# The first embedding projection of a float32 block kernel is computed at the very beginning and kept in SBUF

### Which function is being tuned?

```python
def first_block(x, p, ...):
    for i in range(2):
        x = x + 0.5 * swiglu(rms_norm(x, ln_ffn1[i]), ffn1_w_gu[i], ffn1_w_down[i])   # "ffn0", "ffn2"
        h = rms_norm(x, ln_mix[i])
        x = x + (even_mixer if i % 2 == 0 else odd_mixer)(h, ...)                      # "even", "odd"
        x = x + 0.5 * swiglu(rms_norm(x, ln_ffn2[i]), ffn2_w_gu[i], ffn2_w_down[i])   # "ffn1", "ffn3"
        gate = jax.nn.sigmoid(rms_norm(x, ln_ple[i]) @ ple_w_gate[i])
        x = x + gate * (p[i] @ ple_w_in[i])                                            # "ple0", "ple1"
    return x        # then second_block: a mixer of three branches ("second") and an MLP ("mlp")
```

### What does the change do?

The two weight units of ple0's embedding projection move to the front of the weight stream (units 0 and 1), and p[0] is loaded first of all, by the queue that loads the weights. The loads of the parameters and of x (now in two halves) follow those of units 0 and 1. TensorE opens with 24 matmuls on a tile of ones that nobody reads (`warmed`), then computes the projection (`first_embedding`); VectorE copies its four pairs of tiles from PSUM to `embedded` in SBUF between its other work for the first stage. ple0 begins with the gate units: the first two go through `early_units`, which multiplies both by the high part of `h` before it asks for the low part. What the gate is multiplied by is read from `embedded`. ple1 stays as it was.

```diff
 UNITS_OF = {"ffn": 3 * FJ, "ple": 10, "eve": 22 + 5 + 8, "odd": 17 + 8, "sec": 2 + 96 + 8, "mlp": 2 * FJ2}
 
 
+FIRST_IN, AHEAD, WARM = "ple0", 2, 24
+
+
 class Steps:
 
 
 ...
     MUL, ADD, SUB, MAXOP, MINOP = ALU.mult, ALU.add, ALU.subtract, ALU.max, ALU.min
     par_off, par_n = offsets(PARAMS)
     con_off, con_n = offsets(CONSTS)
-    unit_base, total_units = {}, 0
+    unit_base, total_units = {}, AHEAD
     for s in stages:
-        unit_base[s] = total_units
-        total_units += UNITS_OF[s[:3]]
+        if s == FIRST_IN:
+            unit_base[s] = total_units - AHEAD
+        else:
+            unit_base[s] = total_units
+        total_units = unit_base[s] + UNITS_OF[s[:3]]
 
     ctx = ExitStack()
     with ctx:
 ...
 
         arrived = [sem(f"weights_in_{s}") for s in range(RING)]
         s_hi, s_lo, s_prod = sem("hi_ready"), sem("lo_ready"), sem("products_done")
-        s_first, s_const = sem("x_and_parameters_in"), sem("constants_in")
+        s_par, s_xin = sem("parameters_in"), [sem("x_first_half_in"), sem("x_second_half_in")]
+        s_const, s_more = sem("early_constants_in"), sem("late_constants_in")
+        s_pin_first = sem("first_p_in")
+        s_warm, s_emb, s_kept = sem("warming_operands_set"), sem("embedded_pairs_done"), sem("embedded_pairs_kept")
         s_out, s_pin = sem("out_stored"), sem("p_in")
         s_x = sem("x_ready")
         s_zero, s_spot = sem("mixer_tiles_zeroed"), sem("column_patterns_set")
 ...
 
         def late_act(act, n):
 
+            if n == 0:
+                act_split(act, 1)
             for p_ in range(3 if after_mixer(n) else 0, 4):
+                if n == 0 and p_ % 2 == 0:
+                    act.wait_ge(s_xin[p_ // 2], 16)
                 rounded_pair(act, n, p_)
                 if n == 0 and p_ % 2:
-                    act_split(act, p_ // 2)
-            act_split(act, unit_base[stages[n]] + 2)
-            if n == 0:
-                act.wait_ge(s_const, 16)
+                    act_split(act, AHEAD + p_ // 2)
+            if n:
+                act_split(act, unit_base[stages[n]] + 2)
             for half in range(2):
                 four = slice(4 * half, 4 * half + 4)
                 A.activation(whole[:, four, :], x[:, four, :], ACT.Square).then_inc(s_sq, 1)
+            if n == 0:
+                act_split(act, AHEAD + 2)
+                act.wait_ge(s_const, 16)
             A.activation(root_of[:, 2 * n:2 * n + 1], ones[:, 0:1], ACT.Sqrt)
             if stages[n] == "odd":
                 return
 ...
 
         def late_dve(dve, n):
 
+            if n == 0:
+                dve_split(dve, 1)
             for p_ in range(3 if after_mixer(n) else 0, 4):
-                if n == 0 and p_ % 2 == 0:
-                    dve_split(dve, p_ // 2)
+                if n == 0:
+                    if p_ % 2:
+                        dve.wait_ge(s_prod, nth(p_ // 2))
+                    else:
+                        dve.wait_ge(s_emb, p_ // 2 + 1)
+                    V.tensor_copy(embedded[:, pair_of(p_), :], ps[:, p_, :].rearrange("p (a t) -> p a t", a=2)).then_inc(s_kept, 1)
                 remainder_pair(dve, n, p_)
-            dve_split(dve, unit_base[stages[n]] + 2)
+                if n == 0 and p_ % 2:
+                    dve_split(dve, AHEAD + p_ // 2)
+            if n:
+                dve_split(dve, unit_base[stages[n]] + 2)
             dve.wait_ge(s_sq, sq_at[n] + 2)
             V.tensor_tensor(whole[:, 0:4, :], whole[:, 0:4, :], whole[:, 4:8, :], ADD).then_inc(s_fold, 1)
+            if n == 0:
+                dve_split(dve, AHEAD + 2)
             if stages[n] == "odd":
                 return
             dve_split(dve, unit_base[stages[n]] + 4)
 ...
             V.wait_ge(s_vc, vc.n)
             if own_norm[n]:
                 normed_dve(dve, n)
+
+        def warmed(pe):
+
+            pe.wait_ge(s_warm, 1)
+            for _ in range(WARM):
+                mm(ps[:, 6, 0:T], w_lo[:, RING - 1, 0:P], w_lo[:, RING - 1, P:P + T])
+
+        def first_embedding(pe):
+
+            pe.wait_ge(s_p, 1)
+            for u in range(AHEAD):
+                pe.wait_ge(s_lo, nth(u))
+                for m in range(4 * u, 4 * u + 4):
+                    for k in range(2):
+                        last = wmm(ps[:, m // 2, m % 2 * T:m % 2 * T + T], u, (m % 4) * 2 + k,
+                                   a_hi[:, 2 * k, :], a_lo[:, 2 * k, :], m % 2 == 0 and k == 0, k == 1)
+                    if m % 4 == 1:
+                        last.then_inc(s_emb, 1)
+                last.then_inc(s_prod, 1)
 
         def opening(pe, n, tiles):
 
 ...
                 V.tensor_tensor(a_lo[:, j % f_.bufs, :], o, f(a_hi[:, j % f_.bufs, :]), SUB).then_inc(s_act, 1)
                 dve_split(dve, f_.ahead(j) - (j == f_.n - 1), i)
             turns(dve, f_, "dve", body)
-            if then[:3] == "ple":
+            if then[:3] == "ple" and then != FIRST_IN:
                 ple_in_dve(dve, then)
             if not f_.gated:
                 return
 ...
 
         pin = arena[:, KT * T:KT * T + 2 * T].rearrange("p (a b) -> p a b", a=2)
 
+        embedded = arena[:, ARENA - 13 * T:ARENA - 5 * T].rearrange("p (a b) -> p a b", a=KT)
+
         def ple_in_dve(dve, s):
 
-            dve.wait_ge(s_pin, 16 * (n_ple[s] + 1))
-            if order[s]:
+            if s == FIRST_IN:
+                dve.wait_ge(s_pin_first, 16)
+            else:
+                dve.wait_ge(s_pin, 16 * n_ple[s])
+            if s != FIRST_IN:
                 before = ffns[stages[order[s] - 1]]
                 dve.wait_ge(s_prod, nth(before.down(before.n - 2)))
             cut(a_hi[:, 0:3:2, :], a_lo[:, 0:3:2, :], pin).then_inc(s_p, 1)
 ...
 
         def ple_pe(pe, s):
             base = 8 * n_ple[s]
-            for m in range(KT):
+            if s == FIRST_IN:
+                early_units(pe, order[s], tuple((unit_base[s] + 2 + m, 4 + m) for m in range(2)))
+                norm_pe(pe, order[s])
+            for m in range(2 if s == FIRST_IN else 0, KT):
                 if m >= 3:
                     pe.wait_ge(s_zs, base + m - 2)
                 linear(pe, unit_base[s] + 2 + m, ps[:, 4 + m % 3, 0:T], norm=None if m else order[s])
 ...
                 V.tensor_tensor(tg[:, m % 3, :], ps[:, 4 + m % 3, 0:T], rstd[:, :], MUL).then_inc(s_zs, 1)
                 dve_split(dve, unit_base[s] + 4 + m)
                 dve.wait_ge(s_gate, base + m + 1)
+                if s == FIRST_IN:
+                    dve.wait_ge(s_kept, 4)
                 V.tensor_tensor(ab[:, m % 3, :], sg[:, m % 3, :],
-                                ps[:, m // 2, m % 2 * T:m % 2 * T + T], MUL).then_inc(s_pw, 1)
+                                embedded[:, m, :] if s == FIRST_IN else ps[:, m // 2, m % 2 * T:m % 2 * T + T], MUL).then_inc(s_pw, 1)
                 dve.wait_ge(s_pw, base + m + 1)
                 last = V.tensor_tensor(x[:, m, :], x[:, m, :], ab[:, m % 3, :], ADD)
                 if m % 2:
 ...
             def load(s, u):
                 sp.dma_start(raw[:, s, :], a_w[u].rearrange("a p n -> (a p) n")
                              if not isinstance(u, int) else a_w[u]).then_inc(arrived[s], 16)
-            for dst, src in ((par[:, :], a_par), (x[:, :, :], a_x)):
-                sp.dma_start(dst, src).then_inc(s_first, 16)
             rounds, rest = total_units // RING, total_units % RING
+            sp.dma_start(pin, a_p[:, int(FIRST_IN[3]), :, :]).then_inc(s_pin_first, 16)
             load(0, 0)
             load(1, 1)
+            sp.dma_start(par[:, :], a_par).then_inc(s_par, 16)
+            for half in range(2):
+                four = slice(4 * half, 4 * half + 4)
+                sp.dma_start(x[:, four, :], a_x[:, four, :]).then_inc(s_xin[half], 16)
             early = slice(0, sum(n for _, n in CONSTS[:3]))
             late_ones = slice(early.stop, con_n)
             sp.dma_start(con[:, early], a_con[:, early]).then_inc(s_const, 16)
             load(2, 2)
-            sp.dma_start(con[:, late_ones], a_con[:, late_ones]).then_inc(s_const, 16)
+            sp.dma_start(con[:, late_ones], a_con[:, late_ones]).then_inc(s_more, 16)
             def turns_of(first, end):
 
                 with sp.Fori(first, end) as i:
 ...
                 last.then_inc(s_spot, 1)
                 pool.wait_ge(s_spot, 2 * i_ + 2)
             for s, n in n_ple.items():
-                if order[s] > 1:
-                    pool.wait_ge(s_x, 4 * (order[s] - 1))
+                if s == FIRST_IN:
+                    continue
+                pool.wait_ge(s_x, 4 * (order[s] - 1))
                 pool.dma_start(pin, a_p[:, int(s[3]), :, :]).then_inc(s_pin, 16)
             if "second" in stages:
                 mixers["second"][3](pool)
 ...
 
         @block.tensor
         def _(pe):
+            warmed(pe)
+            first_embedding(pe)
             for n, s in enumerate(stages):
                 if n == 1:
-                    pe.wait_ge(s_const, 16 * 2)
```

(24 more changed lines are left out.)

### What does the profiler show before the change?

The page is one execution under the profiler, slowest core; times in us unless marked ns, Lnnn a source line. Parts: engine busy times, 40 slices in busy tenths (PEclk is TensorE's granted clock), DMA queues, the critical chain, the costliest instruction groups (busy, mean ns, idle before and its releaser), DMA issues.

```text
span 1728.4 us, 37786 instructions
## 1 busy us (share of the span) xinstructions
PE 1671.3 (97%) x14502; PEld 1552.5 (90%) x14502; DVE 1290.1 (75%) x2137; ACT 995.3 (58%) x1562; POOL 5.9 (0%) x21
## 2 busy tenths in 40 slices
PE   7999999999999999999999999989999999899998
PEld 6999999898999989998988999989999998798887
DVE  6777877768777887776867777877887775567676
ACT  5545576445454665445555454678878875445544
POOL 0000000000000000000000000000000000000000
PEclk9999999999999999999999999999999999999999
DMA  6565543125556455554435656445555540145654
GB/s 232 190 192 183 171 134 121 52 88 175 191 186 193 160 170 187 190 182 160 142 106 172 188 189 192 161 162 180 183 183 183 173 157 4 51 148 182 193 186 144
DMA packets 75864, 278.21 MB, mean 161 GB/s; under 512 B 8432, under 2 KB 8688, under 8 KB 75248
## 3 DMA queue, kind: packets, MB, share of 16 engines
q1 hardware_dynamic: 75168, 273.54, 49.2%
q0 software_dynamic: 592, 3.15, 0.5%
HBM read 274.56 MB, written 2.10 MB: 160 GB/s over the span
## 4 chain that ended last, share of the span: by engine, by line
PE 83%; DVE 9%; ACT 6%; issue 2%; DMA 0%; DVEq 0%; SPq 0%; ACTq 0%
PE ps L484 81%; DVE w_lo L473 2%; ACT w_hi L465 2%; PE ps L2487 1%; DVE rstd L616 1%; DVE x L952 1%; DVE h L577 1%; DVE arena L920 0%; DVE arena L924 0%; DMA x<-x_t 0%; DVE arena L665 0%; ACT h L569 0%; DVE a_lo L940 0%; ACT arena L2149 0%; ACT L2812 0%
## 5 line engine op out<-in xcount | busy, mean ns | idle before, releaser
L484 PE MATMUL ps<-h,w_hi 128*128 128x256 f32 (+1 forms) x3380 | 721.5, 303 | 0.0
L473 DVE TENSOR_TENSOR w_lo<-raw,w_hi 128x1024 fp32r<-128x1024 f32 x514 | 621.3, 1214 | 82.8 <-ACT w_hi L465 63.5
L465 ACT ACTIVATE w_hi<-raw 128x1024 fp32r<-128x1024 f32 x514 | 538.7, 1050 | 220.5 <-PE ps L484 201.5
L484 PE MATMUL ps<-h,w_lo 128*128 128x256 f32 x2026 | 576.8, 285 | 23.1 <-DVE w_lo L473 15.8
L484 PEld LDWEIGHTS ps<-h,w_hi 128*128 128x128 f32 x3380 | 544.4, 189 | 26.5
L484 PEld LDWEIGHTS ps<-h,w_lo 128*128 128x128 f32 x2026 | 383.9, 190 | 30.1 <-DVE w_lo L473 14.7
L484 PE MATMUL ps<-h_of_feed_forward,w_hi 128*128 128x512 f32 (+1 forms) x1088 | 351.5, 374 | 0.0
L484 PE MATMUL ps<-h_of_feed_forward,w_lo 128*128 128x256 f32 x1000 | 278.5, 281 | 0.8 <-issue 0.6
L905 ACT ACTIVATE arena<-ps 128x256 f32<-128x256 f32 x208 | 79.3, 383 | 268.1 <-PE ps L484 268.1
L484 PEld LDWEIGHTS ps<-h_of_feed_forward,w_hi 128*128 128x128 f32 x1088 | 198.2, 188 | 36.4
L484 PE MATMUL ps<-a_hi,w_lo 128*128 128x256 f32 x776 | 217.9, 281 | 4.8 <-DVE a_lo L940 4.8
(11 more groups left out here) (370 smaller groups left out, 1442.2 us busy)
## 6 DMA issues: line engine op xcount, KB each, us to landing
raw<-weights SPq DMA_DIRECT2D x514, 512.0 KB, 3.4
con<-shape_constants SPq DMA_DIRECT2D x1, 1584.5 KB, 10.5
x<-x_t SPq DMA_DIRECT2D x1, 1024.0 KB, 5.1
stored<-x POOLq DMA_DIRECT2D x1, 1024.0 KB, 5.0
x<-stored POOLq DMA_DIRECT2D x1, 1024.0 KB, 7.9
out_t<-arena SPq DMA_DIRECT2D x4, 256.0 KB, 2.1
arena<-p_t POOLq DMA_DIRECT2D x2, 256.0 KB, 3.5
arena<-final_gain POOLq DMA_DIRECT2D x1, 512.0 KB, 4.5
```

What stands on the lines that cost most here:

```text
L465: A.activation(w_hi[:, u % RING, 0:n], raw[:, u % RING, 0:n], ACT.Copy).then_inc(s_hi, 1)
L473: V.tensor_tensor(w_lo[:, u % RING, 0:n], raw[:, u % RING, 0:n], f(w_hi[:, u % RING, 0:n]), SUB)\
L484: return TE.matmul(o, lhsT, rhs, start=start, stop=stop, skip_group_check=True)
```

### How fast was the old version?

| what | value |
|---|---|
| time, median of 3 runs | 1730.53 us (1728.02 to 1734.29) |
| profiled execution: its time / its span | 1730.39 us / 1728.4 us |
| TensorE busy | 1671.3 us (97% of the span) |
| VectorE / ScalarE busy | 1290.1 us (75%) / 995.3 us (58%) |
| share of the chain that ended last: TensorE, VectorE, ScalarE | 83%, 9%, 6% |
| one split of a weight unit: ScalarE `w_hi` / VectorE `w_lo` | 1050 ns / 1214 ns |
| the late constants, 1584.5 KB, one transfer, issue to landing | 10.5 us |
| x, 1024 KB, one transfer, issue to landing | 5.1 us |

### What happened to the run time?

The edit hardly moved the run time (+0.19%).

The changed kernel takes 1734.08 us (median; 1730.96 to 1736.23) against 1730.6 us before: a ratio of 1.0019, 95% interval 1.0012 to 1.0026, so 2.1 to 4.5 us slower. The profiled execution has a span of 1732.3 us against 1728.4 us.

The account below looks back on a forecast made before the run. TensorE was taken to set the pace only partly, waiting for VectorE at a stage's head. A gain of about 3.6 us in ple0 and a loss of about 4 us at the start sum to +0.4 us: 1731.0 us, range 1725.5 to 1736.5.

Parts of the forecast that it names:

- The gain in ple0: At ple0's head, removing 5.6 us of embedding matmuls gains about 3.6 us, kept to the end by back-to-back later gates.
- a new stall of almost 3 us before the fourth gate unit: In ple0, the fourth gate's split queues behind gating and scaling; the gate starts near 587.0 us instead of 590.56.
- The loss in the opening: At the kernel's start, late parameters, added splits and copies, and a queued feed-forward unit lose about 4 us, warm-up included.
- The low part of the second feed-forward unit: In the opening, this unit queues behind the late constants, and its w_lo comes near 18.6 us.
- the 5.4 us added behind it: In the opening, after that w_lo, half a unit pair, low parts and the norm's sum take 5.4 us, ending near 24.
- The parameters: At the start, ScalarE waits for them behind 1.25 MB, to about 6.6 us, then splits two units (2.1 us).
- the warm-up: At the kernel's start, the warm-up is included in the loss of about 4 us, without a size of its own.
- this queue: In the opening, the second feed-forward unit also queues behind the late constants; no separate size given.

### Why was the prediction right, and where it was too hopeful?

- **The outcome.** About 0.4 us slower was forecast, 1731.0 us in a range of 1725.5 to 1736.5, most likely within 0.3%. Measured: 1734.08 us, 0.19% slower (0.12 to 0.26). The shape was right: a gain in ple0 and a loss in the opening that outweighs it. The sum was some 3 us short of the measured 3.5 us, and the outcome lies in the range because the range allowed 5.5 us either way.
- **The main cause.** The opening is the stretch from the start of the kernel to the second stretch of up products in its first feed-forward stage. Bringing the projection to the front makes it 8.1 us longer (27.95 us instead of 19.84), while taking the projection out of ple0 saves only 3.5 us there (30.52 us instead of 34.00). With the opening left as before, the projection left out and only ple0's new head kept, the kernel was faster, at a ratio of 0.9965 (0.9947 to 0.9982).
- **The gain in ple0 was sized right.** The forecast was 3.6 us out of 5.6 us of removed matmuls, because those had covered VectorE's adds and cuts, with a new stall of almost 3 us before the fourth gate unit. The trace shows 3.5 us and a stall of 2.89 us. When that unit was split ahead of the norm's sum, ple0 became 1.3 us shorter and a stall of 1.5 us came before the fifth unit: VectorE's order does hold the gates.
- **What was missed there.** A stall of that length was often followed by a fall of TensorE's clock. Six profiled runs had ple0's new head with a stall of 2.86 to 2.89 us; in four of them the granted clock fell to 1.2 GHz right behind it, and the stage took 31.9 to 32.1 us; in the two others it did not, and the stage took 30.4 and 30.5 us. More than a third of the gain is lost when it falls.
- **The loss in the opening was the mis-sized term:** 4 us forecast, 8.1 us measured. The low part of the second feed-forward unit was forecast near 18.6 us and came at 22.4 us; the 5.4 us added behind it were right (22.46 to 27.95 us). Three things had been left out or sized too small:
  - The parameters, on which ScalarE's first split waits, were forecast to land at 6.6 us, behind p and two units. They landed at 8.41 us, and at 7.2 to 7.8 us in four other runs that loaded them in the same place. That split reads no parameters (`w_hi<-raw`); only ScalarE's program puts the wait for them ahead of it, and no run took that wait away. With the parameters loaded first the opening ended 0.29 us sooner, but a run with the old order, in which they landed at 7.80 us, ended it at the same 27.66 us. So the load order isn't shown to bring anything.
  - The projection ran at the lower clock. The 24 warming matmuls ended near 6.0 us, TensorE was idle for 4.99 us, the granted clock fell at 8.2 us and rose again at 15.0 us, and the first unit's 24 products took 4.89 us, where at the later step of 0.12 us they would need some 2.8. With 64 warming matmuls the granted clock did not fall and the opening was 1.2 to 1.5 us shorter (26.49 us, against 27.66 and 27.95 in two runs with 24 and the same order of loads). The forecast counted the warm-up as part of the loss, but not that it could fail. This tells why the forecast was short more than why the two kernels differ: before, too, the first matmuls came 0.21 us apart, from 10.39 to 15.0 us.
  - The second feed-forward unit, now the fourth of the stream in a ring of three, lands behind the late constants. The forecast named this queue without a price of its own. The unit landed at 17.7 us; with its two splits (2.3 us) the low part could not have come before about 20.1 us, an estimate from these rows, and so not at 18.6. In the changed kernel VectorE's order hides the rest of it: VectorE came to this unit only at 21.2 us. With the clock up and the copies moved to ScalarE the load took 8.19 us and held the opening at 26.45 us. With the constants moved behind it as well, the opening ended at 24.59 us.
- **What remains.** With the longer warm-up, the copies on ScalarE and the constants moved, the opening is still 4.75 us longer than before. TensorE's 54 warming and 48 embedding matmuls then run to 16.2 us, ahead of the last copy, the split of the fourth unit and the rest of the opening. Before, TensorE was idle until 10.39 us, but the projection did not fill that time: in this run its first unit's low part was ready only near 9.6 us, and its first product began at 10.40 us, when TensorE used to begin with the feed-forward units. A better order on ScalarE could take off about 1 us at most, since TensorE waited 1.07 us for the fourth unit; that was not tried.
- **What stays open.** The two terms add up to +4.6 us, the measured difference is 2.1 to 4.5 us. Between the two profiles, falls of the clock far from the change also count: +1.5 us near 350 us and -2.2 us near 1475 us. They stand at other places in other runs, and why they come where they do was not tried. The opening itself varies: with the opening of before, another run ended it 0.65 us sooner, its step having fallen to 0.12 us at 13.5 us instead of 15.1. The kernel before was not tried with warming matmuls, so how much of their gain it would have without the change is not known.

The Trainium skill's page "TensorE: Matmul & The Clock Gate", section "What's actually happening", says that the throttled state is the default and that activity releases it. The trace agrees as far as the opening goes: the granted clock fell 2.2 us into the 4.99 us of idle time, and it did not fall where more warming matmuls filled them. The Trainium skill's page "DMA: Bandwidth & Descriptors", section "Queues, rings and completion order", says that each DMA engine takes the descriptors of a ring in order. The trace agrees: a load issued at 10.39 us behind the constants took 8.19 us, against the median of 3.4 us.

### What carries over to other kernels?

Work that fills a stage's idle engine can be worth less than its busy time when it is taken out: here 3.5 us for 5.6 us of matmuls. It can cost more than that when it is put in front of a chain that starts the kernel: here 8.1 us, of which 4.75 us were left after three mends. Follow both chains engine by engine, with the loads in their order. Warming matmuls that ended 5 us ahead of the real ones did not keep the clock up here, and those that lasted until then did, so time them against the landing of the real operands. Before work is moved to an "idle" start, ask what stands in that start's program order and queue behind it. When two holds end at the same time, taking away one of them shows nothing.

### What was not expected of the hardware?

A stall of TensorE of 2.9 us was followed by a fall of the granted clock in four of the six profiled runs with ple0's new head and the old place of the fourth split, and the stage then took 1.4 to 1.7 us longer; a stall of 1.85 us at the beginning of ffn2 was followed by one in a single run of eight. The clock also fell while TensorE was mostly busy: ahead of the fall at 349.5 us, in the even mixer, it was busy for 8.28 of 9.50 us, with one wait of 1.20 us.
